# Two seams between the stages of a decoder step: the sample's work placed under the prompt's, tile 0's rows kept on chip, one group's dense reading packed closer to its use

### What is the reference?

```python
def prompt_layer(x, mem, lp, rel_bias):
    h = rmsnorm(x, lp['norm_mix_w'])
    q, k, v, z, xbc, dt_raw = split_in(h @ lp['w_in'])
    o_att = sink_attention(...)                     # window of 128, 16 heads, 4 kv heads
    xs, dt, bs, cs = ssd_inputs(causal_dwconv(xpad, conv_w, conv_b), dt_raw, dt_bias)
    y, ssm_state = ssd_chunked(xs, dt, A, bs, cs)   # chunks of 128 tokens
    x = x + merge_groups(o_att, y, z, lp)           # two rmsnorms, concat, @ w_out
    mk, mv = memory_kv(mem, lp)
    return layer_tail(x, mk, mv, lp)

def layer_tail(x, mk, mv, lp):
    x = x + memory_attention(rmsnorm(x, lp['norm_mem_w']), mk, mv, lp)   # w_mq, 256 rows, w_mo
    return x + peer_ffn(rmsnorm(x, lp['norm_ffn_w']), lp)
    # peer_ffn: q = x @ peer_wq; for each of 8 heads two top-16 over 128 keys, the best 16 of the
    # 256 sums; out = sum over 128 experts of gate * gelu(u_e . x) * v_e, u and v gathered by row
```

### What was edited?

- The sample's key cache and token rows are loaded during the prompt's attention, and its norm, transposes and q, k, v products are issued in that stage's last turn.
- In the sample's stage tile 0's hidden rows and norm factor are loaded, and after the sample's last matmul TensorE computes tile 0's x, B, C and dt products into the banks where the scan reads them.
- The sample's softplus and convolution no longer stand before the scan's first turn but between its pieces. The convolution works on 96 partitions (8 tokens x 12 column blocks) in place of 8, through a store and a load of its input row.
- Tile 0's normed rows are left in the buffer where the experts read them; the first two routing chunks and key blocks are loaded during the memory reading. Group 1's rows are asked for before the first turn, and the loads of the final gain move to turn 4.
- Group 1's dense reading starts at turn -8 in place of -19 and takes 50 turns in place of 61; it ends at turn 42 as before.
- The sample's state step takes its x rows in eight loads in place of one.

```diff
--- before.py
+++ after.py
...
+        k_cache = spare[:, BANK:BANK + DEC * 256].rearrange("p (b n) -> p b n", b=DEC)
+        own_small = spare[0:DEC, BANK + DEC * 256:]
+        own_ms, own_rstd, own_diag = own_small[:, 0:1], own_small[:, 1:2], own_small[:, 2:2 + DEC]
+        roots = sb("att_roots", [P, 2])
+        oms, orstd = roots[:, 0:1], roots[:, 1:2]
...
-            with sp.Fori(TILES - 3, TILES) as t:
+            sp.dma_start(k_cache, io["cache_swa_k"].rearrange("b s n -> s b n")).then_inc(cache_in, 16)
+            sp.wait_ge(x_seen.sem, x_seen.last(TILES))
+            sp.dma_start(x[0:DEC, :], io["x_sample"]).then_inc(x_in.sem, 16)
+            with sp.Fori(TILES - 3, TILES - 1) as t:
...
+            def own_rows():
+                pe.wait_ge(x_in.sem, x_in.this(TILES))
+                pe.wait_ge(own_diag_ready, 1)
+                pe.wait_ge(front_fills.free[0], front_fills.at("xT0", TILES))
+                for b in range(DB):
+                    ins = nc.tensor.matmul(psum[0][:, b * DEC:(b + 1) * DEC], x[0:DEC, b * P:(b + 1) * P], own_diag, start=True, stop=True)
+                ins.then_inc(own_turned, 1)
+            def own_project(bank, name, col, n):
+                pe.wait_ge(own_hT_ready, 1)
+                pe.wait_ge(front_fills.free[bank], front_fills.at(name, TILES))
+                for b in range(DB):
+                    for j in range(4):
+                        nc.tensor.matmul(psum[bank][32 * j:32 * j + DEC, 0:n], own_hT[:, b, :], w_qkv[:, b, col + j * n:col + (j + 1) * n],
+                                         start=(b == 0), stop=(b == DB - 1), skip_group_check=True)
...
+            own_rows()
             turn(TILES - 1, None, None)
             turn_back(TILES - 1, 1)
+            own_project(1, "xT1", 0, 256)
+            own_project(2, "p0", D, P)
+            pe.drain()
...
+            act.wait_ge(x_in.sem, x_in.this(TILES))
+            nc.scalar.activation(junk[0:DEC, :], x[0:DEC, :], ACT.Square, accum_out=own_ms).then_inc(own_ms_ready, 1)
...
+                    dve.wait_ge(own_turned, 1)
+                    nc.vector.tensor_tensor(own_hT[:], psum[0][:, 0:DB * DEC].rearrange("p (b t) -> p b t", b=DB),
+                                            gain[:, :, None].broadcast_to([P, DB, DEC]), ALU.mult).then_inc(own_hT_ready, 1)
...
+            dve.wait_ge(own_rstd_ready, 1)
+            nc.vector.tensor_scalar(own_diag, ident[0:DEC, 0:DEC], own_rstd, None, ALU.mult).then_inc(own_diag_ready, 1)
+            turn(TILES - 1, None, None, own=True)
...
-            sp.dma_start(x[:], io["x_sample"]).then_inc(x_in, 16)
-            sp.dma_start(k_cache[:], io["cache_swa_k"].rearrange("b s n -> s b n")).then_inc(cache_in, 16)
...
+            sp.dma_start(shared["tile_hT"][:].rearrange("p b t -> p (b t)"), io["hT"][0:P, :]).then_inc(tile_in, 16)
+            sp.dma_start(shared["tile_rstd"][:], io["rstd"][0:P, :]).then_inc(tile_in, 16)
...
-            pe.wait_ge(x_in, 16)
-            pe.wait_ge(diag_ready, 1)
-            for b in range(DB):
-                ins = nc.tensor.matmul(psum[0][:, b * DEC:(b + 1) * DEC], x[:, b * P:(b + 1) * P], rstd_diag[:], start=True, stop=True)
-            ins.then_inc(x_turned, 1)
-            pe.wait_ge(hT_ready, 1)
-            project(1, w_qkv, 0, 256).then_inc(projected, 1)
-            project(2, w_qkv, D, P).then_inc(projected, 1)
-            pe.wait_ge(cache_in, 32)
...
+            pe.wait_ge(tile_in, 32)
+            for bank, col, n in ((2, D, BANK), (3, D + BANK, BANK), (0, D + 2 * BANK, BANK), (1, D + CONV_DIM, SSD_HEADS)):
+                for b in range(DB):
+                    nc.tensor.matmul(psum[bank][:, 0:n], shared["tile_hT"][:, b, :], w_zx[:, b, col:col + n], start=(b == 0), stop=(b == DB - 1))
+            pe.drain()
...
-            dve.drain()
-            dve.wait_ge(rstd_ready, 1)
-            nc.vector.tensor_scalar(rstd_diag[:], ident[0:DEC, 0:DEC], rstd[:], None, ALU.mult).then_inc(diag_ready, 1)
-            for j in range(STRIPS):
-                nc.vector.tensor_copy(bias[strip(j, HEADS)], shared["bias_row"][:])
-                nc.vector.tensor_copy(sink[strip(j, HEADS)], shared["sink_col"][:])
...
-            for e in (hT_in, rstd_in, stored):
-                sp.sem_inc(e.sem, 16)
-            load(0)
+            sp.sem_inc(hT_in.sem, 32)
+            sp.sem_inc(rstd_in.sem, 32)
+            sp.sem_inc(stored.sem, 16)
...
-            sp.dma_start(past[:], io["state_conv"]).then_inc(own_loaded, 16)
-            for k in range(CONV - 1):
-                sp.dma_start(weights[:, k, :], io["conv_w"][k:k + 1, :].broadcast_to([DEC, CONV_DIM])).then_inc(own_loaded, 16)
+            sp.dma_start(io["own_x"], own_x).then_inc(own_x_stored, 16)
+            sp.dma_start(own_past[:, 0:CONV - 1, :], io["own_past"]).then_inc(own_loaded, 16)
+            sp.dma_start(own_conv[:], io["own_conv"]).then_inc(own_loaded, 16)
...
-            sp.wait_ge(own_weighed, 1)
-            sp.dma_start(last_weight, io["conv_w"][CONV - 1:CONV, :].broadcast_to([DEC, CONV_DIM])).then_inc(own_last_in, 16)
-            sp.dma_start(own_bias, io["conv_b"].broadcast_to([DEC, CONV_DIM])).then_inc(own_last_in, 16)
+            sp.wait_ge(own_x_stored, 16)
+            sp.dma_start(own_past[:, CONV - 1, :], io["own_x"].rearrange("b (j c) -> (b j) c", c=P)).then_inc(own_loaded, 16)
...
+            def carried(name, u):
+                _, full = begin(name, u)
+                pe.sem_inc(full, 1)
             def turn(t, u):
                 back, front = t is not None, u is not None
                 if back:
                     tokens(t)
                     decays(t, 0)
-                if front:
+                if front and not back:
+                    for name in ("x0", "x1", "x2", "dt"):
+                        carried(name, u)
+                if front and back:
                     pe.wait_ge(hT_in.sem, hT_in.this(u))
                     project("x0", u)
...
+            def own_exp():
+                act.wait_ge(own_neg_ready, 1)
+                nc.scalar.activation(own_e[:], own_neg[:], ACT.Exp).then_inc(own_e_ready, 1)
+            def own_log():
+                act.wait_ge(own_u_ready, 1)
+                nc.scalar.activation(own_neg[:], own_u[:], ACT.Ln).then_inc(own_log_ready, 1)
+            def own_silu():
+                act.wait_ge(own_convolved, 1)
+                nc.scalar.activation(cv_own, cv_own, ACT.Silu).then_inc(own_cv_ready, 1)
...
-            act.wait_ge(loaded, 48)
-            nc.scalar.activation(rate[:], rate[:], ACT.Exp).then_inc(rates_ready, 1)
-            act.wait_ge(own_neg_ready, 1)
-            nc.scalar.activation(own_e[:], own_neg[:], ACT.Exp).then_inc(own_e_ready, 1)
-            act.wait_ge(own_u_ready, 1)
-            nc.scalar.activation(own_neg[:], own_u[:], ACT.Ln).then_inc(own_log_ready, 1)
-            act.wait_ge(own_convolved, 1)
-            nc.scalar.activation(cv_own, cv_own, ACT.Silu).then_inc(own_cv_ready, 1)
...
+                if first:
+                    dve.wait_ge(rates_ready, 1)
+                    nc.vector.tensor_scalar(rate[:], rate[:], -1.0, None, ALU.mult)
...
-                    middle(u)
+                    middle(u, not back)
+                if not back:
+                    own_dt_raw()
                 if back:
...
+                if not back:
+                    own_softplus()
+                if front:
...
+                if not back:
+                    own_convolution()
                 if back:
...
-                dve.wait_ge(own_loaded, 16 * CONV)
-                for k in range(CONV - 1):
-                    nc.vector.tensor_tensor(weights[:, k, :], weights[:, k, :], past[:, k, :], ALU.mult)
-                dve.drain()
-                dve.sem_inc(own_weighed, 1)
...
-                dve.wait_ge(own_last_in, 32)
-                nc.vector.tensor_tensor(last_weight, last_weight, own_x, ALU.mult)
-                dve.drain()
-                nc.vector.tensor_tensor(cv_own, cv_own, last_weight, ALU.add)
+            def own_convolution():
+                dve.wait_ge(own_loaded, 48)
+                nc.vector.tensor_tensor(own_past[:], own_past[:], own_conv[:, 0:CONV, :], ALU.mult)
+                dve.drain()
+                nc.vector.tensor_tensor(own_past[:, 0:2, :], own_past[:, 0:2, :], own_past[:, 2:4, :], ALU.add)
+                dve.drain()
+                nc.vector.tensor_tensor(cv_own, cv_own, own_past[:, 1, :], ALU.add)
+                dve.drain()
+                nc.vector.tensor_tensor(cv_own, cv_own, own_conv[:, CONV, :], ALU.add).then_inc(own_convolved, 1)
                 dve.wait_ge(own_log_ready, 1)
                 nc.vector.tensor_tensor(own_raw[:], own_raw[:], own_neg[:], ALU.add).then_inc(own_dt_ready, 1)
-                dve.drain()
-                nc.vector.tensor_tensor(cv_own, cv_own, own_bias, ALU.add).then_inc(own_convolved, 1)
...
-            own_step()
-            turn(None, 0)
```

(84 more changed lines are left out.)

132 lines of the change are left out of this document (57 added, 75 removed).

### What does the profiler show before the change?

The page is one execution under the profiler, slowest core; times in us unless marked ns, Lnnn a source line. Parts: engine busy times, 40 slices in busy tenths (PEclk is TensorE's granted clock), DMA queues, the critical chain, the costliest instruction groups (busy, mean ns, idle before and its releaser), DMA issues.

```text
span 4068.0 us, 50818 instructions
## 1 busy us (share of the span) xinstructions
PE 3087.5 (76%) x16019; PEld 1431.4 (35%) x16019; DVE 2457.7 (60%) x5530; ACT 1312.6 (32%) x3938; POOL 1312.4 (32%) x1194
## 2 busy tenths in 40 slices
PE   8887789777897787888786768877698667665654
PEld 3444345344443333333353323423334321122211
DVE  2444565523666888745467983546867754558874
ACT  2443233201243334223344432424323322223231
POOL 0000243001343333334433443334333333434443
PEclk9998899888898898999798889898898878778886
DMA  6111000556999999999999999999999999999997
GB/s 220 42 36 61 18 16 15 204 197 258 406 394 416 400 417 384 415 419 420 398 418 417 402 404 419 417 413 419 405 414 400 386 419 419 413 417 417 418 399 320
DMA packets 250311, 1349.91 MB, mean 332 GB/s; under 512 B 30507, under 2 KB 57972, under 8 KB 116516
## 3 DMA queue, kind: packets, MB, share of 16 engines
q0 software_dynamic: 148608, 1082.20, 64.9%
q1 hardware_dynamic: 100740, 264.74, 17.5%
q10 hardware_dynamic: 720, 0.00, 0.0%
HBM read 1313.42 MB, written 35.60 MB: 332 GB/s over the span
## 4 chain that ended last, share of the span: by engine, by line
DMA 28%; PE 17%; DVE 17%; ACT 5%; issue 4%; DVEq 3%; ACTq 1%; POOL 0%; SPq 0%; POOLq 0%
DMA ex_ring<-in_expert_uv,ex_idx 25%; DVE ex_ring L3511 9%; PE psum L2794 7%; PE psum L3054 3%; PE psum L3073 2%; PE psum L2770 2%; ACT ex_diag L3213 2%; DVEq L3514 1%; DMA ex_chunk<-in_read_wq 1%; ACT ex_weight L3208 1%; DVE ex_match L3472 1%; DVE ex_match L3464 1%; ACT ex_dots L3204 1%; ACT L3204 1%; DMA ex_chunk<-in_cache_mem_v 1%
## 5 line engine op out<-in xcount | busy, mean ns | idle before, releaser
L2794 PE MATMUL psum<-ex_ring,ex_diag 64*64 64x512 f32 x8192 | 1229.0, 724 | 737.8 <-ACT ex_diag L3213 719.5
L2711 POOL DMA_INDIRECT ex_ring<-in_expert_uv,ex_idx x1024 | 1159.6, 1132 | 1900.3 <-PE psum L2794 1677.3
L3511 DVE CUSTOM_DVE_ANT_0 ex_ring<-ex_ring,ex_x_rows 128x1024 f32<-128x1024 f32 x1024 | 1246.9, 1225 | 779.6 <-DMA ex_ring<-in_expert_uv,ex_idx 703.7
L2794 PEld LDWEIGHTS psum<-ex_ring,ex_diag 64*64 64x64 f32 x8192 | 300.8, 151 | 1413.1 <-ACT ex_diag L3213 971.2
L3204 ACT ACTIVATE ex_dots<-ex_dots 128x2 f32<-128x2 f32 x512 | 104.2, 203 | 1788.5 <-DVEq L3514 1781.9
L3213 ACT ACTIVATE ex_diag<-ex_unit,ex_weight 128x64 f32<-128x64 f32 x1024 | 300.6, 340 | 35.3
L2770 PE MATMUL psum<-ex_xT,ex_chunk 128*128 128x256 f32 (+2 forms) x1280 | 284.1, 369 | 11.3 <-DMA ex_chunk<-in_route_wq 10.0
L2770 PEld LDWEIGHTS psum<-ex_xT,ex_chunk 128*128 128x128 f32 x1280 | 217.5, 206 | 178.2 <-issue 150.4
L3208 ACT ACTIVATE ex_weight<-ex_gates,ex_dots 128x1 f32<-128x1 f32 x1024 | 246.3, 287 | 36.9 <-issue 1.7
L3054 PE MATMUL psum<-ex_chunk,pair_turned_rows 128*128 128x512 f32 (+1 forms) x512 | 240.8, 609 | 0.0
L1202 PE MATMUL psum<-w_zx,ssd_hT 128*128 128x512 f32 (+1 forms) x480 | 185.9, 544 | 17.7 <-DMA ssd_hT<-scratch_hT 17.3
(11 more groups left out here) (522 smaller groups left out, 3361.2 us busy)
## 6 DMA issues: line engine op xcount, KB each, us to landing
ex_chunk<-in_route_wq SPq DMA_DIRECT2D x80, 512.0 KB, 8.4
ex_chunk<-in_w_out SPq DMA_DIRECT2D x64, 512.0 KB, 8.1
ex_ring<-in_expert_uv,ex_idx POOLq DMA_INDIRECT x1024, 16.1
ex_chunk<-in_read_wq SPq DMA_DIRECT2D x32, 512.0 KB, 8.2
ex_chunk<-in_w_mo SPq DMA_DIRECT2D x32, 512.0 KB, 8.0
w_zx<-in_w_in SPq DMA_DIRECT2D x1, 10304.0 KB, 36.3
ex_chunk<-in_zx_blocks SPq DMA_DIRECT2D x20, 512.0 KB, 16.8
w_out<-in_w_out SPq DMA_DIRECT2D x2, 4096.0 KB
```

The source lines that it names most:

```text
L2711: nc.gpsimd.indirect_dma_start(out=ring[:, n % RING, :], out_offset=None, in_=io["expert_uv"], in_offset=bass.IndirectOffsetOnAxis(ap=idx[ ...
L2794: ins = nc.tensor.matmul(psum[r][c * HP:(c + 1) * HP, :], diag[half, q % 3, s, :], ring[half, n % RING, D + c * BANK:D + (c + 1) * BANK], ...
L3511: nc.vector.tensor_tensor_reduce(ring[:, n % RING, 0:D], ring[:, n % RING, 0:D], x_rows[:, tile % 3, :], 1.0, 0.0, ALU.mult, ALU.add, dots ...
```

### How long did it take before?

| | |
|---|---|
| median of 3 runs | 4075.78 us (4075.74 to 4077.24) |
| profiled execution | 4069.88 us, span 4068.0 us |
| PE / DVE / ACT / POOL busy | 76% / 60% / 32% / 32% |
| DMA, moved over the span | 1349.91 MB, mean 332 GB/s |
| DMA share of time from 1000 to 3500 us | 0.99 to 1.02 in every stretch, 395 to 414 GB/s |
| PE busy from 1000 to 1200 us | 169.41 us of 200, granted clock 0.91 |
| chain that ended last, largest parts | gathers landing 25%, DVE dot products 9%, PE weighted sums 7% |

### Faster or slower?

Faster: a run takes 0.56% less time than it did.

The changed kernel takes 4054.64 us (4046.68 to 4056.92, 4 runs) against 4076.51 us before (4075.74 to 4077.27, 4 runs): a ratio of 0.9944, 95% interval 0.9932 to 0.9956, so 22 us less. The two profiled executions took 4053.89 and 4069.88 us, 16 us apart; their spans are 4052.1 and 4068.0 us.

The account below looks back on a forecast made before the run. Bound by a chain of short stages up to the first gather, then by full DMA engines. Gains of 33 and 16 us, less 7, 6 and 3 given back, were netted at 33 us: 4043 us, range 4020 to 4062.

Parts of the forecast that it names:

- the side: Whole kernel: faster at chance 0.92, within 0.2% at 0.05, slower at 0.03.
- the first seam: From the attention's end to the scan: overlapped sample work and tile 0's products bring the scan forward, 33 us in all.
- the give-back: Behind the gathers' start and ahead of the sample's state step: costs of 7, 6 and 3 us against the gain.
- 38 less 5: Scan's start: filter near 420 in place of 458.08, 38 us, less 5 for the sample's convolution.
- 14 us expected: Sample stage: q, k, v work overlaps the attention's tail; the stage still opens near 379 with key transposes, about 14 us.
- 24 of the 64 records: Tile 0's x, B, C projections: 24 of 64 matmuls in 25.13 us, to run under the sample's hand-over.
- the forecast 412: Scan's first eviction on VectorE: near 412 instead of 453.09, the sample's own step no longer standing before it.
- The second seam: Routing ahead of the first gather: no row round trip, about 6 us; first top-8 not behind dense-reading evictions, 10 us.
- moved bytes: Start of the gathers: some six weight chunks of 0.5 MB cross it, costing 7 us at 410 GB/s.
- a busier TensorE: Group 1's products packed into 50 turns instead of 61, where TensorE was busy 85%: costs 6 us.
- more loads before the sample's state step: Sample's state step: seven more loads ahead of it, costing 3 us.
- The strongest counter-case: Turns 0 to 42: TensorE becomes the limit, the ring starves, the sooner start is lost in full, 4078 us; no separate chance.

### Why was the prediction right on the side and put the gain at one and a half times what came?

The forecast was 4043 us, 33 us less; measured were 4054.64 us, 22 us less (ratio 0.9944, interval 0.9932 to 0.9956). The side and the path were right, an earlier start of the gathers with part of it given back. The sizes were not: the first seam's gain was half of what was forecast, and the give-back came by another cause.

**The main cause of the outcome.** The change starts the first expert gather 34.0 us sooner (975.6 to 941.6) by shortening the chain of stages ahead of it: 15.6 us up to the end of the memory reading (930.1 to 914.5) and 18.5 from there on. It then loses 18.5 us of this again, 16.1 of them in the first 36 turns of the expert stage, because TensorE waits there for weight chunks of the output product: 24.0 us over the kernel, where it was none. With a fifth weight-chunk buffer, the same schedule and the same bytes but for the final gain, which was left out with its two loads of 128 KB, the kernel took 4036.15 us, and the gathers kept 35.2 us of lead to the end. The table follows this through one trace of each kernel. "Packed" is group 1's dense reading (the output product and memory reading of the next pair of tiles) in 50 turns instead of 61. "w_out" and "chunks" are TensorE's waits between the first and the 73rd gather, for chunks of the output product and for all weight chunks:

```
                                            first     last   between   w_out  chunks      median
before                                      975.6   4013.6    3037.9     0.0    13.4     4076.51
the change                                  941.6   3998.1    3056.5    22.4    25.6     4054.64
before, with the packed reading alone       967.1   4014.3    3047.2    10.5    14.4     4072.28
change, tile 0's products in the scan       959.1   4020.1    3061.0    19.7    24.0     4071.58
change, packed reading undone               950.9   3989.3    3038.4     0.0    23.5     4053.04
change, five chunk buffers                  941.1   3978.4    3037.3     6.4     8.3     4036.15
five buffers, packed reading undone         955.4   3993.4    3038.0     3.7    13.9     4046.89
before with five chunk buffers              983.1   4024.4    3041.3     4.3    15.2     4073.75
```

The three kernels with the reading packed and four buffers need 9 to 23 us more between the gathers than the kernel before, and they are the three with the longest waits for `w_out`. The other five lie within 4 us of each other. The waits for all chunks do not sort the kernels so: with the packing undone TensorE waited 23.5 us, was 11.6 us behind the kernel before at the 41st gather, and had made up all but 0.5 us at the last. Why those waits are made up and the ones for `w_out` are not, no run isolates.

**How lateness reaches the gathers.** A chunk is asked for when its buffer's last reader is done, so with four buffers its load is issued when the fourth use before its own is over. With the reading from turn -19 on, 80 of the 128 records of the group's output product stood ahead of the first weighted sum (1010.34), and 48 followed it. With the reading from turn -8 on, 12 records stand ahead of it (953.18), and 116 must be fed while gathers of 1 MB are in flight. The loads themselves are not slower than before: on the chain of waits in these turns chunks took 13.5 and 23.5 us before, and 11 to 25.5 us after. TensorE works in order: while it waits for weights, the weighted sums behind them wait too, and the ring's nine buffers are not given back. GpSimd issued no gather for 14.6 us up to 1010.83 and for 16.6 us up to 1050.64, each time waiting for a weighted sum, and the DMA share from 1020 to 1060 us is 0.83. The Trainium skill, "DMA: Bandwidth & Descriptors", section "Rules for kernel authors", says to issue a load early and wait for it late; the run with five buffers, which asks one use earlier, agrees with it, as it took 18.5 us less by the medians and 13 by the ratios.

**The step that failed most: the first seam, put at 33 us.** This is the sample's work moved under the prompt's attention, and tile 0's x, B, C and dt products moved into the sample's stage. The scan's filter came 17.6 us sooner, where 38 less 5 were forecast, and the scan's end 14.5 us (TensorE's last matmuls, 741.07 to 726.56). Two terms were mis-sized. First, the sample's rows were taken as free under the tail of the attention; the stage after it was to open near 379 us, as it did before (378.67). But the attention's last transposes ended 6.1 us later, and the sample's stage opened at 386.18. ScalarE, which works in order, met the squares of the sample's rows ahead of a tile's exponentials and waited 13.56 us for the rows' load; the exponentials started at 313.09 in place of 307.63. From the transposes of one tile's q to those of the next TensorE took 47.9 us (289.30 to 337.16) in place of 42.8 (290.63 to 333.43), 5.1 us more. Of the 14 us expected, 5.4 arrived (scores at 392.39 against 397.78). Second, tile 0's products were taken as 24 of the 64 records of a 25.13 us row. All 64 records are these products: 32 matmuls in the source leave 64 records. They took 22.56 us, not the 9.4 that 24 of 64 records would take, and set the end of the stage at 430.1. The two misses (14 less 5.4, and 22.56 less 9.4) make 21.8 us, and the scan's first eviction on VectorE came at 433.19, 21 us after the forecast 412. The products are still worth their place: with them back in the scan the way to the scan's first transposes took 11.7 us more, and the kernel 4071.58 us.

**The second seam, put at 16 us, was right, even low.** This is tile 0's rows kept on chip (6 us) and the packed reading, which no longer stands ahead of the routing's top-8 (10 us). From TensorE's last product of the memory reading to the first gather it took 45.5 us before (930.1 to 975.6) and 27.1 after (914.5 to 941.6), 18.5 us less. The round trip of the rows gave 6.3 of them (idle time before the routing's transposes 12.72 to 6.42 us). For the packed reading two runs agree: undone in the changed kernel, the first gather came 9.3 us later, and alone in the kernel before, 8.5 us sooner.

**The give-back, put at 16 us, had about the right size and the wrong reason.** That 18.5 us came is luck, as none of its three terms did. It was made of moved bytes (7 us), a busier TensorE (6) and more loads before the sample's state step (3). The bytes did move: 94.1 MB between the first and the 73rd gather against 91.2 before (246.9 us at 381 GB/s and 230.8 at 395). But with five buffers 93.8 MB passed in 232.8 us, so they cost 2 us at most. TensorE was hardly busier (202.7 us against 200.2 in this stretch), it was idle. The state step cost 0.5 us: from the memory's first transposes to the reading's, 86.2 us before and 86.7 after. The strongest counter-case, that the ring of nine starves, was right in kind. It took 18.5 of 34.0 us, not all, and it came by late weights and not by a TensorE at its limit.

**What stays open.** How much of the loss is due to four buffers, and how much to small loads beside the chunks, is not separated. The change issues two loads of the final gain (128 KB each) and two of a tile's rows (256 KB each) in turn 4, just ahead of the chunk that landed after 25.5 us, and TensorE waited 8.6 us for that chunk. The five-buffer kernels leave the two gain loads out. The packed reading alone, in the kernel before, has all four loads ahead of its first gather; it shows no wait like that one, but it shows the next, of 9.9 us against 11.2, and it loses 9.3 us where the change loses 18.6. With the reading unpacked the same four loads in turn 4 lost nothing between the gathers (3038.4). A run of the change with these loads elsewhere and four buffers would tell; there is none. The fifth buffer gave 13 us by the ratios with the reading packed, but also some 10 unpacked, where no trace shows a loss between the gathers to give back. The value of the packed reading with five buffers, 4 to 11 us, is not clear of noise. The two medians of the packed and the unpacked reading with four buffers agree, though the traces differ by 18 us between the gathers and 9 at the first: the unpacked one was profiled in its fastest run, 8.5 us under its median. Keeping tile 0's rows on chip was not undone alone. And the traces carry 16 of the measured 22 us.

### What carries over to other kernels?

Work moved out of a prologue into a stage where DMA is full needs its loads asked for earlier, by the time that one takes to land there (11 to 25.5 us here): look for new idle time of the engine that works in order, in front of a product's weights, and add one buffer before judging the schedule. Do not place a small operation that waits for a fresh load ahead of the main work of an engine that works in order. Follow one counted event (the n-th gather) through both traces: the table of its lead says at once in which turns a gain is lost. Do not take the sum of an engine's waits for the loss: two kernels here waited 25.6 and 23.5 us for chunks in the same turns, and only the first lost by it. Count a product's cost by the whole row of its records, not by the number of calls in the source.

### What did the runs show of the hardware?

- Loads of 0.5 MB on the chain of waits behind the first gathers, with the DMA engines near full, took 13.5 and 23.5 us from issue to first use in the kernel before, and 11.0, 25.5, 19.3 and 10.9 us in the changed one. The page's median for the routing chunks (8.4 us before, 15.1 in the changed kernel) does not follow the loss: it is 15.1 with five buffers too.
- The float32 matmuls leave two records each in the trace: tile 0's 32 (24 of 512 columns, 8 of 16) left 64, and a record of the output product, of 512 columns, has a median duration of 592 ns.
- A load of 32 KB into 8 partitions, issued at 299.97 behind one of 1 MB, was first used at 312.03, 12 us later. From 299 to 313 us, with the key cache's 1 MB on its way, the DMA share was 0.76 at only 115 GB/s; from 941 to 982 us it was 0.96 at 391 GB/s.
- Executions of one kernel differed by some 10 us: the changed kernel's four by 10.2 us and 21 of the kernel before by 13.3 us. The traces show such differences already in the prompt's attention, where one execution with the same instructions opened the next stage 6.5 us later than another.
